# Decay and second gated-input factor by token halves, two late pieces of TensorE work reordered

## What was changed

Exp now runs by halves: the first half's at its old place, the second half's just ahead of the second half's Tanh. The product with (1 + a) leaves `gated_input` for `recur`, where it runs on one half after the wait for the root. On TensorE the fourth tile's gates (`decay_gates(3)`, `input_gates(3)`) come ahead of late piece 4, and the last state transpose ahead of late piece 5. The wait for the fifth staging copy moves from ahead of the residual gates to ahead of the transpose of the last states.

```diff
-            def decay(j):
+            def decay(h, j):
                 act.wait_ge(evac_a, NC * (2 * J + j + 1))
-                act.activation(a_t[j], m_t[j], ACT.Exp, scale=k4[:, 1, j:j + 1], bias=k4[:, 1, j:j + 1]).then_inc(a_done, 1)
+                act.activation(a_t[j][:, span(h)], m_t[j][:, span(h)], ACT.Exp, scale=k4[:, 1, j:j + 1],
+                               bias=k4[:, 1, j:j + 1]).then_inc(a_done, 1)
             def half_tanh(h, j):
-                act.wait_ge(a_done, j + 1)
+                act.wait_ge(a_done, J * h + j + 1)
...
-            decay(0)
+            decay(0, 0)
...
             for j in range(J):
+                decay(1, j)
                 half_tanh(1, j)
             for j in range(J):
                 root(1, j)
...
             def gated_input(j):
                 dve.wait_ge(evac_b, NC * (2 * J + j + 1))
-                own(dve.scalar_tensor_tensor(out=g_t[j], in0=gx_t[j], scalar=1.0, in1=cb[:, j, :], op0=ALU.add,
-                                             op1=ALU.mult))
-                dve.scalar_tensor_tensor(out=g_t[j][:, 1:TOK], in0=a_t[j][:, 1:TOK], scalar=1.0, in1=g_t[j][:, 1:TOK],
-                                         op0=ALU.add, op1=ALU.mult).then_inc(q_done, 1)
+                dve.scalar_tensor_tensor(out=g_t[j], in0=gx_t[j], scalar=1.0, in1=cb[:, j, :], op0=ALU.add,
+                                         op1=ALU.mult).then_inc(q_done, 1)
...
                 dve.wait_ge(m_done, J * h + j + 1)
+                dve.wait_ge(a_done, J * h + j + 1)
+                rest = slice(1, HALF) if h == 0 else slice(HALF, TOK)
+                own(dve.scalar_tensor_tensor(out=g_t[j][:, rest], in0=a_t[j][:, rest], scalar=1.0, in1=g_t[j][:, rest],
+                                             op0=ALU.add, op1=ALU.mult))
...
             turn_state(2, 6, 4 * (KA - 1), lambda j: tail_a[:, j, 120:240])
-            late_piece(4)
             decay_gates(3)
             pe.wait_ge(tails, 2)
             turn_state(3, 6, KB - 1, lambda j: tail_bp[:, j, :])
             input_gates(3)
+            late_piece(4)
+            turn_state(4, 6, NB * (KB - 1), lambda j: tail_b[:, j, :])
             late_piece(5)
-            turn_state(4, 6, NB * (KB - 1), lambda j: tail_b[:, j, :])
...
-            pe.wait_ge(st_cp, 5)
             pe.wait_ge(tails, 3)
             gates(M_GTM, 4, 2)
...
                 if t == 1:
                     pe.wait_ge(hend_done, J)
+                    pe.wait_ge(st_cp, 5)
```

More of the change, by code:

```diff
@@ L987, in _ @@
             decay_gate(1)
-            decay(1)
+            decay(0, 1)
             half_tanh(0, 1)
@@ L995, in _ @@
             decay_gate(2)
-            decay(2)
+            decay(0, 2)
             half_tanh(0, 2)
@@ L1001, in _ @@
             decay_gate(3)
-            decay(3)
+            decay(0, 3)
             half_tanh(0, 3)
```

## What the kernel has to compute

```python
gate_a = einsum(xh, w_ga) + b_ga
gate_x = einsum(xh, w_gx) + b_gx
log_a = -RG_C * sigmoid(gate_a) * softplus(-lam)
a = exp(log_a)
mult = sqrt(-expm1(2.0 * log_a))      # 1.0 at the first prompt token
bterm = mult * sigmoid(gate_x) * x    # + a * h0 at the first sample token
h = associative_scan(a, bterm)        # h[t] = a[t] * h[t-1] + bterm[t]
mix = concat([ya, h * gelu(u_y)]) @ w_out
x = x + gt_m * mix
```

## Baseline

| | before |
|---|---|
| median of three | 1206.53 us (1205.38 to 1208.4) |
| profiled execution, its own time | 1207.77 us |
| its span | 1206.0 us |
| TensorE busy | 1161.5 us (96%) |
| VectorE busy | 950.8 us (79%) |
| ScalarE busy | 422.2 us (35%) |
| GpSimd busy | 528.2 us (44%) |

### One profiled run, no edit

The page is one execution under the profiler, slowest core; times in us unless marked ns, Lnnn a source line. Parts: engine busy times, 40 slices in busy tenths (PEclk is TensorE's granted clock), DMA queues, the critical chain, the costliest instruction groups (busy, mean ns, idle before and its releaser), DMA issues.

```text
span 1206.0 us, 16625 instructions
## 1 busy us (share of the span) xinstructions
PE 1161.5 (96%) x6099; PEld 1039.0 (86%) x6099; DVE 950.8 (79%) x1091; ACT 422.2 (35%) x715; POOL 528.2 (44%) x327
## 2 busy tenths in 40 slices
PE   6698999989999999999999999999999999999995
PEld 2598999978878889899899899899899898898894
DVE  1759999996787656768678878778778778778778
ACT  4843344322795434132331231231231231231226
POOL 0227778532302101748544534534534534534525
PEclk9899999989979999999999999999999999999998
DMA  9523343321525101011020120120120120120113
GB/s 295 199 70 103 106 124 106 105 70 53 159 73 179 41 1 35 35 57 49 1 71 25 46 70 25 44 70 24 45 70 23 47 70 22 48 70 21 49 52 148
DMA packets 80813, 87.39 MB, mean 72 GB/s; under 512 B 3816, under 2 KB 61440, under 8 KB 80771
## 3 DMA queue, kind: packets, MB, share of 16 engines
q1 hardware_dynamic: 78949, 85.82, 23.1%
q10 hardware_dynamic: 1822, 1.00, 0.3%
HBM read 81.72 MB, written 5.08 MB: 72 GB/s over the span
## 4 chain that ended last, share of the span: by engine, by line
PE 78%; issue 11%; DVE 6%; DMA 2%; ACT 1%; DVEq 1%; SPq 1%; ACTq 0%
PE ps L1962 12%; PE ps L1963 12%; PE ps L1965 12%; PE ps L2073 8%; PE ps L2072 8%; PE ps L2071 8%; PE ps L1790 3%; PE ps L1792 3%; PE ps L1791 3%; DVE ps L1379 2%; DMA ada<-in_w_ada 2%; PE ps L1798 1%; PE ps L1969 1%; PE ps L1968 1%; PE ps L1821 1%
## 5 line engine op out<-in xcount | busy, mean ns | idle before, releaser
L615 POOL TENSOR_TENSOR w_lo<-raw,w_hi 128x1024 fp32r<-128x1024 f32 (+1 forms) x52 | 99.7, 1940 | 261.8 <-ACT w_hi L1137 178.3
L1540 DVE TENSOR_TENSOR ps<-ps,gt_p 128x1024 f32<-128x1024 f32 x136 | 167.6, 1233 | 45.7 <-PE ps L1965 45.5
L1962 PE MATMUL ps<-wd_hi,ff_hi 128*128 128x512 f32 x512 | 199.4, 389 | 0.0
L1963 PE MATMUL ps<-wd_lo,ff_hi 128*128 128x512 f32 x512 | 199.4, 389 | 0.0
L1790 PE MATMUL ps<-act_hi,w_hi 128*128 128x384 f32 (+1 forms) x528 | 176.2, 334 | 5.2 <-POOL w_lo L464 4.6
L1791 PE MATMUL ps<-act_lo,w_hi 128*128 128x384 f32 (+1 forms) x528 | 172.8, 327 | 0.0
L1792 PE MATMUL ps<-act_hi,w_lo 128*128 128x384 f32 (+1 forms) x528 | 172.8, 327 | 0.0
L1542 DVE TENSOR_TENSOR x<-x,ps 128x1024 f32<-128x1024 f32 x136 | 166.2, 1222 | 4.7
L1965 PE MATMUL ps<-wd_hi,ff_lo 128*128 128x512 f32 x512 | 157.8, 389 | 0.0
L1379 DVE SCALAR_TENSOR_TENSOR ps<-ga,caw,ps 128x1024 f32<-128x1024 f32 x112 | 134.2, 1284 | 0.0
L464 POOL TENSOR_TENSOR w_lo<-raw,w_hi 128x1024 fp32r<-128x1024 f32 x22 | 53.5, 2441 | 174.4 <-ACT w_hi L723 93.7
(11 more groups left out here) (302 smaller groups left out, 2351.3 us busy)
## 6 DMA issues: line engine op xcount, KB each, us to landing
raw<-in_w_up SPq DMA_DIRECT2D x32, 512.0 KB, 4.2
raw<-in_w_down SPq DMA_DIRECT2D x32, 512.0 KB, 3.3
raw_ada<-in_w_ada SPq DMA_DIRECT2D x24, 512.0 KB, 4.2
ada<-in_w_ada SPq DMA_DIRECT2D x8, 1024.0 KB, 14.9
x<-in_x_prompt SPq DMA_DIRECT2D x16, 512.0 KB, 8.1
raw<-in_w_in SPq DMA_DIRECT2D x16, 512.0 KB, 5.2
raw<-in_w_out SPq DMA_DIRECT2D x8, 512.0 KB, 3.7
ada_late<-in_w_ada SPq DMA_DIRECT2D x8, 512.0 KB, 4.5
```

The source lines that it names most:

```text
L615: pool.tensor_tensor(dst, src, high.bitcast(F32), ALU.subtract).then_inc(sum_lo, 1)
L1540: dve.tensor_tensor(src, src, gt_p[:, :], ALU.mult).then_inc(gated, 1)
L1962: mm(out, ah, wh, start=(k == 0), stop=False)
L1963: mm(out, ah, wl, start=False, stop=False)
```

## On the chip

Slower: a run takes 0.54% more time than it did.

The kernel became slower: 1213.68 us (median of six executions, 1211.61 to 1215.16) against 1206.59 us for the kernel before beside it (1205.38 to 1208.4). The ratio is 1.0054, with a 95% interval of 1.0039 to 1.0068, that is 4.7 to 8.2 us. In 25 later executions the kernel before had a median of 1207.58 us. The predicted time was 1210.2 us.

The account below looks back on a forecast made before the run. Output-product tiles are bound by TensorE, except when waiting for VectorE's recurrence. With the table load, 1.7 us (ScalarE) and 3.2 us (VectorE) make 4.9, less 1.2 slack: 1206.5 + 3.7 = 1210.2 us, range 1206.4 to 1214.5.

Parts of the forecast that it names:

- The later second half: Final states of the second half's recurrence come 3.6 us later, or 4.9 us if Exp after Silu needs a table load.
- ScalarE's part: Four late Exp halves before the second half's roots: first root 0.4 us later, 1.7 us with a table load.
- VectorE's part: Each of four second-half recurrences gets a product of 0.76 us, about 0.8 us with its wait: 3.2 us in all.
- The load itself: On ScalarE, Exp after Silu may need its table loaded, 1.28 us; the forecast takes the case with the load.
- the slack of 1.2 us: Last states were ready at 375.0 us and TensorE transposed them at 376.2 us; this slack is taken off the delay.
- a clock drop after the new gap: On TensorE after its idle time before the third tile: would add some us, not included in 1210.2 us.
- ScalarE's earlier arrival at the second half: The shortened first half, with four early Exp of 1.29 us half as long, starts ScalarE's second half earlier.
- help for the first tile: The removed staging wait and moved late piece only help TensorE's first output tile to start; no separate size given.
- 0.4 us for the first root: Second half's first root on ScalarE comes this much later without a table load, after late Exp eats the earlier start.
- The earlier first half: VectorE reaches the first product's low part some 2.4 us earlier, through shorter Exp and products; lost again at the third tile.
- The rival: Second half's recurrence not delayed, so the 2.4 us earlier start survives: 1204.1 us; chance of faster 0.08.

## Review

### Why the direction and the mechanism were right, and why the loss was larger than forecast

**Main cause.** Splitting Exp and the product with (1 + a) by halves moves work from ahead of the first half, where its absence gained nothing in the end, to ahead of and in between the second half's scans, on which TensorE's third and fourth tiles of the output product wait. The last states came 5.1 us later (59.80 to 64.91 us after the first Exp table load), TensorE, which had not waited for them at all, idled 5.0 us, and then ran the transposes and the third tile's first part at half clock, which cost another 1.85 us. With the split alone in the kernel it took 1215.2 us, against 1207.58 us before; with the reordering alone 1205.06 us.

**The later second half, said to be 4.9 us with a table load.** Right: it is 5.1 us, and the parts came out too, ScalarE's in part by luck (see below). ScalarE's part was forecast as 1.7 us with the load of 1.28 us for Exp after Silu; VectorE's first second-half operation came 1.96 us later. VectorE's part was forecast as 3.2 us for four products; one recurrence went from 3.55 us (358.45 to 362.00 us) to 4.34 us, four times 0.79, which is 3.16 us. With the late Exp and its load moved back to the early place the kernel took 1207.04 us; with the four products moved ahead of the root's wait instead, 1208.01 us. Each of the two brings the last states about 3 us earlier, and that is enough to take away the low clock too, which is why each alone gives back nearly all.

**The load itself.** The trace decided it: Tanh follows Silu with no load in the kernel before, but Exp follows Silu only after a load of 1.28 us. The Trainium skill, "ScalarE: Activation LUTs", section "What ACT_TABLE_LOAD costs", gives about 1283 ns for one load; the 1.28 us of every load here agree.

**The step that failed: the low clock was left out of the sum.** The prediction took the slack of 1.2 us off the 4.9 us, got 3.7 us for the third tile's start, and only said that a clock drop after the new gap would add some us. The transposes of the last states started 3.96 us later (376.17 - 315.17 = 61.00 us and 381.69 - 316.73 = 64.96 us from the first table load): that part of the sum was right. Then they took 0.68 us instead of 0.35, and the third tile 12.52 us instead of 11.00. These 0.33 + 1.52 = 1.85 us are the term that the sum set to zero: 3.96 + 1.85 = 5.81 us, and from the fourth tile on both kernels run for 817.7 us. The kernel before had a row to price it by: its first tile began at a granted clock of 0.51 (352.3 to 356.6 us) and took 12.97 us (352.32 to 365.29 us), 1.97 us more than its third; no idle time stood ahead of it, so the row shows a price and not when it is due. A gap of 5.0 us was followed by a granted clock of 0.50; gaps of 1.58 and 1.94 us at the same place, in the two kernels just named, were followed by 1.00. What remains between 5.81 us and the difference of the medians, 7.1 us, is inside the interval of 4.7 to 8.2 us and is not explained by the stage; against the 25 later executions of the kernel before the difference is 6.1 us.

**What was credited to the wrong part.** The prediction put ScalarE's earlier arrival at the second half down to the shorter first half, and allowed the reordering no more than help for the first tile. Its 0.4 us for the first root, less 3.2 us of late Exp, counts on a lead of 2.8 us; it let each early Exp become half as long, and each fell only from 1.29 to 0.81 us. With the split alone, ScalarE ends the last weight copy ahead of the second half's Exp 1.2 us earlier than before (36.95 against 38.14 us from the first table load); with the reordering as well it is 3.1 us (35.08 us). The reordering brings the fourth tile's gates earlier, for which ScalarE waited 1.48 us with the split alone and not at all with both. So the split alone delayed VectorE's first second-half operation by 3.82 us (43.28 to 47.10 us), and only the reordering brought this down to 1.96 us. That the forecast of 1.7 us came so near is luck: a lead put too high for the split, and one of the reordering that was left out, made up for each other.

**The wait for the last states is a symptom.** The prediction counted through the last states to the third tile. That gave the right size, but the wait does not make the loss. With those transposes moved into the middle of the third tile, the kernel took 1214.39 us and the same ratio, 1.0054: TensorE then waited 3.99 us ahead of the fourth tile for VectorE. VectorE's chain itself is late: scans, low parts, residual adds. Its second residual add ends 5.1 us later than before in the changed kernel and 5.0 us later in this one. With Exp or the products moved early, the fourth tile too waited 0.17 us for that add and started 0.05 and 0.06 us after its end. For the changed kernel this gives an estimate of what the low clock cost: the add ended at 77.54 us from the first table load, so at full clock the fourth tile could have started at most 1.4 us before its 78.95 us. At least 4.4 of the 5.81 us would have been lost to VectorE's chain alone.

**The earlier first half.** Right in size, by luck, and worth nothing. VectorE reached the low part of the first product 2.7 us earlier (34.76 to 32.03 us from the first table load), and the first tile started by as much earlier; 2.4 us were forecast, from the shorter Exp and products. But with the split alone VectorE was there only 0.45 us earlier (349.82 - 315.51 = 34.31 us), with the reordering alone 1.91 us (348.04 - 315.19 = 32.85 us): most of the lead came from the part of the change that the sum left out. The tile's lead ended in the 5.0 us gap, as the prediction said. The rival, in which the lead survives for 1204.1 us, fell.

### What to carry to other kernels

When work is cut in halves so that a consumer can start on the first half, the postponed half lands on the way to the second; look at which of the two the later consumers wait for, and whether the engine is idle there, as VectorE was for 6.2 us in which the four products fit. Removing the wait that the profile shows first is no gain if the same late chain releases the next wait too. When a change has two parts, run each alone: here a forecast of the right size rested in part on the wrong one. Price a new gap of several us on TensorE with the time after it at the low clock as well, from a row of the same kernel.

### What the runs showed of the hardware

- The idle of 5.0 us ahead of the third tile was followed by a granted clock of 0.50 (1.2 GHz) in the stretch of 380 to 385 us; the clock was 1.00 again by 390 us. In the kernel with the transposes in the third tile, idle times of 3.99 and 0.37 us did the same to the fourth tile (granted clock 0.65 in the stretch of 390 to 395 us, 1.93 us more from there to the end).
- The tiny copy of the last states on GpSimd (128 x 8 elements) took 0.19 us where VectorE ran only an operation on 8 elements per partition, 0.74 us beside the new split product on VectorE, and 2.27 us beside VectorE's subtraction of 128 x 2048 elements, with whose end it ended. The Trainium skill, "GPSIMD Engine Reference", section "1. Specifications", says that GpSimd shares its SBUF interfaces with VectorE and contends with VectorE's instructions that have two SBUF inputs; the trace agrees, by these durations. No run moved that subtraction, so what the 2.27 us cost in the end stays open.
